# Expert half tiles of a hybrid trunk: products with the high part of the weights first, the low part last, the output copies moved into the next expert, and constant products in the attention heads

### Which function is being tuned?

```python
def moe_swiglu(h, router, e_gate, e_up, e_down):
    logits = (h @ router).astype(jnp.float32)
    top_vals, top_idx = lax.top_k(logits, TOP_K)
    gates = jax.nn.softmax(top_vals, axis=-1)
    combine = jnp.sum(jax.nn.one_hot(top_idx, N_EXPERTS, dtype=jnp.float32) * gates[..., None],
                      axis=-2).astype(h.dtype)
    y = jnp.zeros_like(h)
    for e in range(N_EXPERTS):
        y = y + combine[..., e:e + 1] * swiglu(h, e_gate[e], e_up[e], e_down[e])
    return y
```

### Which lines change?

Three things. In each half tile of an expert, the four (gate, up) or the two pairs (down) of products with the high part of the weights and of the tokens come first, after a wait for the high part alone; then those with the low part of the tokens; then, after a wait for the low part of the weights, those with that part. The number of products is the same. The loop over experts is turned by one: expert 0 is written out ahead of it, its body holds an odd expert and the next even one (three times, experts 1 to 6), and expert 7 is written out behind it; the copies of the sums to `ye` are done by ScalarE in the next expert, behind the high part of that expert's half tile 2 (the last expert's at its end). In the attention loop of layer 0, `keep_busy(3, 3)` in steps 1 to 3 and `keep_busy(9, 3)` in steps 4 to 6 put 36 products of constants into bank 3:

```diff
--- before.py
+++ after.py
@@ -517,11 +517,11 @@
         def all_experts(engine, r, expert):
 
             base = 0 if r is None else r * (NE // 2)
+            expert(r, base, 0, 0, False)
             with engine.Fori(0, NE // 2 - 1) as i:
-                for q in range(2):
-                    expert(r, i if r is None else base + i, q, i * 2 + q, False)
-            for q in range(2):
-                expert(r, base + (NE // 2 - 1), q, NE - 2 + q, q == 1)
+                for q in (1, 2):
+                    expert(r, (i if r is None else base + i) + q // 2, q % 2, i * 2 + q, False)
+            expert(r, base + (NE // 2 - 1), 1, NE - 1, True)
 
         def wait_split_input(engine, n):
 
@@ -952,10 +952,20 @@
                 act.wait_ge(xTe_ready, passed(pair, q, KD * ahead + 4 * b + 4, KD))
                 act.activation(x_hi[:, 4 * b:4 * b + 4, :], xT[:, 4 * b:4 * b + 4, :], ACT.Copy).then_inc(xhi_ready, 1)
 
+            def evict_outputs(pair, q):
+
+                act.wait_ge(ysum_done, passed(pair, q, 1, 1))
+                act.wait_ge(ye_stored, passed(pair, q, 16, 16))
+                act.activation(ye[0:CAP, 0:512], ps[2][0:CAP, :], ACT.Copy).then_inc(ye_left, 1)
+                act.activation(ye[0:CAP, 512:1024], ps[3][0:CAP, :], ACT.Copy).then_inc(ye_right, 1)
+
             def expert(r, pair, q, e, final):
+                first_of_round = type(e) is int and e == 0
                 for u in range(2 * NT):
                     if u + SPLITS - 1 < 2 * NT or not final:
                         hi_expert(pair, q, u + SPLITS - 1)
+                    if u == 0 and not first_of_round:
+                        evict_outputs(pair - (1 - q), 1 - q)
                     kind, g = order[u // 2]
                     if kind == 0 and u % 2:
                         act.wait_ge(g_done, passed(pair, q, g + 1, GROUPS))
@@ -973,10 +983,8 @@
                         gathered_gain(pair, q, 1, (u - U_GATHER) // 2)
                     if u in (U_NEXT + 1, U_NEXT + 3) and not final:
                         gathered_hi(pair, q, 1, (u - U_NEXT) // 2)
-                act.wait_ge(ysum_done, passed(pair, q, 1, 1))
-                act.wait_ge(ye_stored, passed(pair, q, 16, 16))
-                act.activation(ye[0:CAP, 0:512], ps[2][0:CAP, :], ACT.Copy).then_inc(ye_left, 1)
-                act.activation(ye[0:CAP, 512:1024], ps[3][0:CAP, :], ACT.Copy).then_inc(ye_right, 1)
+                if final:
+                    evict_outputs(pair, q)
 
             def one_round(r):
                 first = 0 if r is None else r * (NE // 2)
@@ -1694,6 +1702,8 @@
                     for c in range(NC4):
                         last = pe.matmul(ps[3][:, 0:T], ch_mean[:, :], conv[:, c, :], start=(c == 0), stop=(c == NC4 - 1))
                     last.then_inc(ln_mean, 1)
+                if 1 <= i < 7:
+                    keep_busy(3 if i < 4 else 9, 3)
                 if 1 <= i <= H:
                     turn_probs(i - 1)
                 if i >= 2:
@@ -1880,9 +1890,9 @@
             def expert(r, pair, q, e, final):
                 for u in range(2 * NT):
                     if u < 2:
-                        pe.wait_ge(xlo_ready, passed(pair, q, u + 1, 2))
+                        pe.wait_ge(xhi_ready, passed(pair, q, u + 1, 2))
                     kind, g = order[u // 2]
-                    pe.wait_ge(lo_ready, passed(pair, q, 2 * RING + u + 1, 2 * NT))
+                    pe.wait_ge(hi_ready, passed(pair, q, u + 1, 2 * NT))
                     if kind < 2:
                         w = [v[:, u % SPLITS, :].rearrange("p (k n) -> p k n", k=KD // 2) for v in (w_hi, w_lo)]
                         o = ps[up_bank(g) if kind else g % 2][:, :]
@@ -1893,28 +1903,35 @@
                                 pe.wait_ge(htok_ready, passed(pair, q, g, GROUPS))
                         if kind == 0 and g > 1 and u % 2 == 0:
                             pe.wait_ge(htok_ready, passed(pair, q, g - 1, GROUPS))
-                        for kk in range(KD // 2):
-                            k = (u % 2) * (KD // 2) + kk
+                        ks = [(u % 2) * (KD // 2) + kk for kk in range(KD // 2)]
+                        for kk, k in enumerate(ks):
                             last = pe.matmul(o, x_hi[:, k, :], w[0][:, kk, :], start=(k == 0), stop=False)
                             if kk == 0:
                                 last.then_inc(split_used, 1)
-                            pe.matmul(o, x_hi[:, k, :], w[1][:, kk, :], start=False, stop=False)
-                            last = pe.matmul(o, x_lo[:, k, :], w[0][:, kk, :], start=False, stop=(k == KD - 1))
+                        if u < 2:
+                            pe.wait_ge(xlo_ready, passed(pair, q, u + 1, 2))
+                        for kk, k in enumerate(ks):
+                            pe.matmul(o, x_lo[:, k, :], w[0][:, kk, :], start=False, stop=False)
+                        pe.wait_ge(lo_ready, passed(pair, q, 2 * RING + u + 1, 2 * NT))
+                        for kk, k in enumerate(ks):
+                            last = pe.matmul(o, x_hi[:, k, :], w[1][:, kk, :], start=False, stop=(k == KD - 1))
                         if u % 2:
                             last.then_inc((g_done, u_done)[kind], 1)
                     else:
                         w = [v[:, u % SPLITS, :].rearrange("p (k n) -> p k n", k=CPG // 2) for v in (w_hi, w_lo)]
                         if u % 2 == 0:
                             pe.wait_ge(hlo_ready, passed(pair, q, g + 1, GROUPS))
-                        for kk in range(CPG // 2):
-                            f = (u % 2) * (CPG // 2) + kk
-                            rows = slice(f * P, (f + 1) * P)
-                            first, last_f = g == 0 and f == 0, g == GROUPS - 1 and f == CPG - 1
-                            for a, b, st, en in ((h_hi, 0, first, False), (h_hi, 1, False, False), (h_lo, 0, False, last_f)):
+                        for n, (a, b) in enumerate(((h_hi, 0), (h_lo, 0), (h_hi, 1))):
+                            if n == 2:
+                                pe.wait_ge(lo_ready, passed(pair, q, 2 * RING + u + 1, 2 * NT))
+                            for kk in range(CPG // 2):
+                                f = (u % 2) * (CPG // 2) + kk
+                                rows = slice(f * P, (f + 1) * P)
+                                first, last_f = g == 0 and f == 0 and n == 0, g == GROUPS - 1 and f == CPG - 1
                                 for half in range(2):
                                     last = pe.matmul(ps[2 + half][:, :], a[:, g % 2, rows], w[b][:, kk, half * 512:(half + 1) * 512],
-                                                     start=st, stop=en)
-                                    if kk == 0 and a is h_hi and b == 0 and half == 0:
+                                                     start=first, stop=last_f and n == 2)
+                                    if n == 0 and kk == 0 and half == 0:
                                         last.then_inc(split_used, 1)
                         if last_f:
                             last.then_inc(ysum_done, 1)
```

### Where does the old version spend its time?

The page is one execution under the profiler, slowest core; times in us unless marked ns, Lnnn a source line. Parts: engine busy times, 40 slices in busy tenths (PEclk is TensorE's granted clock), DMA queues, the critical chain, the costliest instruction groups (busy, mean ns, idle before and its releaser), DMA issues.

```text
span 1468.8 us, 18722 instructions
## 1 busy us (share of the span) xinstructions
PE 1423.6 (97%) x7312; PEld 1195.8 (81%) x7312; DVE 1143.9 (78%) x955; ACT 957.0 (65%) x845; POOL 63.4 (4%) x96
## 2 busy tenths in 40 slices
PE   7999999999999999999999999999999999999997
PEld 7967999988877888888778888878888888888775
DVE  5895555545765888888888888878888889889996
ACT  4434443434653777877777777787787777777674
POOL 5000000003001100000000000000000000001100
PEclk9988999999999999999999999999999999999999
DMA  9611555558634899999989999999999999999980
GB/s 273 220 59 58 170 175 174 202 183 320 213 115 188 316 409 400 365 389 373 380 344 375 384 368 375 390 338 373 375 369 399 371 385 371 376 384 370 409 311 31
DMA packets 156767, 443.56 MB, mean 302 GB/s; under 512 B 7840, under 2 KB 44920, under 8 KB 156680
## 3 DMA queue, kind: packets, MB, share of 16 engines
q1 hardware_dynamic: 152040, 425.47, 76.8%
q0 software_dynamic: 4496, 16.32, 2.9%
q10 hardware_dynamic: 144, 0.52, 0.1%
HBM read 427.02 MB, written 15.27 MB: 301 GB/s over the span
## 4 chain that ended last, share of the span: by engine, by line
PE 88%; DVE 6%; ACT 3%; issue 2%; DMA 1%; SPq 0%; POOL 0%; POOLq 0%; ACTq 0%; DVEq 0%
PE bank L1915 20%; PE bank L1898 13%; PE bank L1902 13%; PE bank L1901 13%; PE bank L1571 8%; PE bank L1573 8%; PE bank L1572 8%; PE bank L1927 2%; DVE work L1114 1%; DVE w_lo L1357 1%; ACT w_hi L941 1%; DVE l_w L1051 1%; DMA ring<-in_l_w_in_dram 1%; ACT l_w L767 1%; PE bank L1866 0%
## 5 line engine op out<-in xcount | busy, mean ns | idle before, releaser
L1357 DVE TENSOR_TENSOR w_lo<-ring,w_hi 128x2048 fp32r<-128x2048 f32 x336 | 767.8, 2290 | 121.2 <-ACT w_hi L941 121.2
L941 ACT ACTIVATE w_hi<-ring 128x2048 fp32r<-128x2048 f32 x336 | 643.9, 1918 | 140.9 <-PE bank L1898 90.2
L1898 PE MATMUL bank<-w_hi,x_hi 128*128 128x512 f32 x896 | 355.0, 396 | 9.9 <-issue 6.7
L1902 PE MATMUL bank<-w_hi,x_lo 128*128 128x512 f32 x896 | 349.5, 390 | 0.0
L1901 PE MATMUL bank<-w_lo,x_hi 128*128 128x512 f32 x896 | 348.9, 389 | 0.0
L1051 DVE TENSOR_TENSOR l_w<-ring,l_w 128x2048 fp32r<-128x2048 f32 x62 | 142.0, 2291 | 113.8 <-ACT l_w L767 113.6
L1898 PEld LDWEIGHTS bank<-w_hi,x_hi 128*128 128x128 f32 x896 | 168.3, 188 | 43.2 <-DVE w_lo L1357 5.7
L1901 PEld LDWEIGHTS bank<-w_lo,x_hi 128*128 128x128 f32 x896 | 168.5, 188 | 38.4 <-issue 5.6
L1902 PEld LDWEIGHTS bank<-w_hi,x_lo 128*128 128x128 f32 x896 | 168.2, 188 | 36.0
L767 ACT ACTIVATE l_w<-ring 128x2048 fp32r<-128x2048 f32 x62 | 118.5, 1913 | 67.0 <-PE bank L1571 54.7
L1571 PE MATMUL bank<-n_hi,l_w 128*128 128x256 f32 x544 | 153.1, 281 | 2.5 <-DVE n_lo L1043 1.8
(11 more groups left out here) (311 smaller groups left out, 1268.1 us busy)
## 6 DMA issues: line engine op xcount, KB each, us to landing
ring<-in_l_e_gate_dram SPq DMA_DIRECT2D x56, 2048.0 KB, 9.9
ring<-in_l_e_up_dram SPq DMA_DIRECT2D x56, 2048.0 KB, 9.9
ring<-in_l_e_down_dram SPq DMA_DIRECT2D x56, 2048.0 KB, 10.3
ring<-in_l_w_in_dram SPq DMA_DIRECT2D x12, 1024.0 KB, 8.6
ring<-in_l_w_gate_dram SPq DMA_DIRECT2D x11, 1024.0 KB, 5.2
ring<-in_l_w_up_dram SPq DMA_DIRECT2D x11, 1024.0 KB, 7.8
ring<-in_l_w_in_dram SPq DMA_DIRECT2D x5, 2048.0 KB, 10.0
ring<-in_l_w_down_dram SPq DMA_DIRECT2D x5, 2048.0 KB, 7.8
```

Source lines behind the costliest of these rows:

```text
L941: act.activation(split_view(w_hi, u), unit_view(s, u), ACT.Copy).then_inc(hi_ready, 1)
L1357: dve.tensor_tensor(split_view(w_lo, u), unit_view(s, u), split_view(w_hi, u).bitcast(F32), ALU.subtract).then_inc(lo_ready, 1)
L1898: last = pe.matmul(o, x_hi[:, k, :], w[0][:, kk, :], start=(k == 0), stop=False)
L1902: last = pe.matmul(o, x_lo[:, k, :], w[0][:, kk, :], start=False, stop=(k == KD - 1))
```

### What were the times without the change?

| | before |
|---|---|
| time, median of 3 runs | 1471.09 us |
| profiled execution: its own time / its span | 1470.46 us / 1468.8 us |
| TensorE (PE) busy | 1423.6 us (97%) |
| VectorE (DVE) busy | 1143.9 us (78%) |
| ScalarE (ACT) busy | 957.0 us (65%) |
| share of TensorE in the chain that ended last | 88% |
| mean DMA rate over the span | 302 GB/s |
| mean granted TensorE clock | 0.992 |

### What was predicted before the run?

TensorE was taken to bound the experts, with only its idle time to win. Order of products 3.5, moved copies 0.5 and constant products 2.5 made 6.5 us off 1471.09, so 1464.5 us, range 1459 to 1470.

### Did it help?

The changed kernel takes 1457.84 us (median of 4 runs, 1457.09 to 1458.54). The kernel before, run beside it, takes 1473.57 us (median of 4, 1470.92 to 1477.88). The forecast took the kernel before at 1471.09 us, the median of fewer runs; against that time the changed kernel is 13.3 us faster. The two profiled executions differ by 13.4 us of span (1468.8 and 1455.4 us), since the profiled execution of before (1470.46 us) was its fastest.

The account below looks back on a forecast made before the run.

Parts of the forecast that it names:

- What bounds the experts: Experts: TensorE is the bound, 48 products in 10.88 us; order and a satisfied extra wait cost nothing.
- the one on the loop's jumps back: Expert loop: 6.7 us of TensorE issue read as the jump back; stays, less 0.5 us, with two jumps still.
- The strongest way named for a slower time: Loop's new entry adds about 3.5 us fetch stall, constants delay heads, waits given back: about 1475 us; slower 0.03.
- The order of the products: Experts: high part first gives 8 products, 1.8 us, before the low part is needed; 3.5 of 4.7 us won.
- The constant products in the attention heads: Attention, layer 0: constant products hold the clock; 3.5 us with 7 chances in 10, so 2.5 us.
- the stretch of 8.53 us: Attention, 109.63 to 118.16 us, nearly all TensorE: shrinks towards 4.3 us if the clock holds.
- their own cost: Attention: the 36 constant products take at most 5.4 us at full clock, mostly hidden as VectorE sets the pace before.
- the term of 2.5 us: Attention: gain counted in the sum for the constant products, 3.5 us with 7 chances in 10.
- the discount for the clock: Attention: 7 chances in 10 given to the 3.5 us from constant products, which lowered it to 2.5 us.
- Copying an expert's sums in the next expert: Expert loop: ScalarE no longer copies sums beside the jump back, taking 0.5 us off TensorE's issue time.

Follow-up runs that it names:

- the moved kernel: The kernel before with 17 transposes of the identity added at TensorE's very start, moving the expert loop's first instruction on by 33 instructions; 1468.83 us, ratio 0.9968.

### Why was the prediction wrong?

The forecast was 1464.5 us, 1459 to 1470; the kernel takes 1457.84. The direction was right and the sum (6.5 us) too small by more than half. Of the 9.1 us between the two gains, 2.5 us are the kernel before, whose median was 1473.57 us beside the changed one and 1471.09 us when the forecast was made.

What bounds the experts: right. TensorE does 48 products in 10.88 us before and after, and the additional wait in each half tile costs nothing.

The step that failed is the one on the loop's jumps back. It said that the 6.7 us of TensorE's issue time would stay, less 0.5 us, since there are still two jumps back over a body of the same size. Issue fell to 2.5 us, and a jump back from 4.27 and 3.91 us to 1.54 and 1.56. The cause is the position of the loop's first instruction in the blocks in which TensorE's code is fetched, which every part that adds or removes TensorE code ahead of the loop moves (here the constant products, and the expert written out ahead of the loop). The kernel before had one stall at the jump and a second one 12 products behind it (2.68 and 2.48 us), where its first block of code ended; in the changed kernel the first block holds enough products, and the second stalls are gone. With nothing but 15 transposes at TensorE's start, which put the loop of the changed kernel back at the position of before modulo 256 instructions, a second stall of 2.2 us came back 12 products behind each jump and the kernel took 1464.34 us, 6.5 us more (at most 1.1 of them from the transposes). With 25 transposes the stall came after three products, lasted 4.30 us, and the kernel took 1470.89 us: most of the gain was gone, with every intended part of the change in place. The kernel before, with nothing but 17 transposes there (33 instructions), took 1468.83 us, 5.1 us less. This one cause, which the forecast had at nothing, is worth about 5.4 us of the 15.7 (6.5 less 1.1); the two traces give 5.1 us.

The table has all eight traces, two jumps each. The second column counts TensorE's instructions from the loop's first one to the next block's end, taken at 195 modulo 256, where the stalls put it; the cost of the jumps is the time over a boundary between experts without a jump. Transposes are added at TensorE's start.

| kernel | to the block's end | first stalls, us | second stalls, us | both jumps cost, us | time, us |
|---|---|---|---|---|---|
| before | 29 | 0.84, 0.70 | 2.68, 2.48 | 8.2 | 1473.57 |
| before, new order of products alone | 29 | 0.85, 1.25 | 3.04, 2.25 | 10.1 | 1467.27 |
| before, constant products alone | 141 | 1.92, 1.27 | none | 5.6 | 1466.60 |
| before, 17 transposes | 252 | 2.30, 2.56 | none | 7.3 | 1468.83 |
| changed | 58 | 1.22, 1.25 | none | 3.1 | 1457.84 |
| changed, without constant products | 202 | 0.92, 1.75 | none | 3.2 | 1461.13 |
| changed, 15 transposes | 29 | 1.53, 1.07 | 2.24, 2.23 | 9.8 | 1464.34 |
| changed, 25 transposes | 9 | 1.34, 0.94 | 4.30, 4.30 | 16.7 | 1470.89 |

The strongest way named for a slower time, a further fetch stall at the loop's new entry, did not come: the boundary there takes 85.34 us, and others without a jump 85.21 to 85.31 us.

The order of the products was forecast at 3.5 us, taken from 4.7 us of waits for low parts. The mechanism is right and the size was off. Alone it made the kernel 6.3 us faster (1467.27 us), and by marks in the traces it wins 1.5 us at the start of the experts, 3.5 us from the end of expert 6 on and about 0.4 us at each boundary before. The rows of waits gave 4.7 us of direct waiting, and did not show the 0.4 us at each boundary; the runs do not show what makes these up.

The constant products in the attention heads were forecast at 3.5 us with 7 chances in 10, so 2.5 us. With them the granted clock is 1.00 where it was 0.50 from 100 to about 118 us, and the stretch of 8.53 us that the forecast saw shrinking towards 4.3 us takes 4.42. But their own cost was mis-sized. The forecast had at most 5.4 us for 36 products, mostly hidden. The program makes two matmuls of each (72 in all), they take 8.0 us, and the stretch begins 1.5 us later because of them, so that of 4.1 us won by the clock some 2.6 are left. With the constant products alone the products behind the stretch start 2.5 us sooner than before (119.34 against 121.88 us). Without them the changed kernel takes 1461.13 us, 3.3 us more, of which the traces show 2.3 there. That the term of 2.5 us came near is luck: the discount for the clock, which held, stood in for the cost that was left out.

Copying an expert's sums in the next expert was forecast at 0.5 us, and was not run alone. What the order of products (6.3), the constants (3.3) and the position (5.4) leave of the 15.7 us is 0.7 us, for these copies and for whatever else the turned loop does, and that is within the spread of the runs. That the change took ScalarE's two table loads of 1.28 us out of the loop body is seen in the traces; that it brought time is not shown.

What stays open is the length of the first stall, at the jump itself. It lies between 0.70 and 2.56 us in the 16 jumps of the table; at one and the same distance of 29 instructions it goes from 0.70 to 1.53 us, and it is longest (2.30 and 2.56 us) where the loop begins just behind a block's end. No run here tells what sets it. It also leaves one gain in part unexplained: the kernel before with 17 transposes is 5.1 us faster by the medians, and its one trace shows 0.9 us of that at the jumps.

### What carries over to other kernels?

A stall put down to issue a fixed number of instructions behind a loop's jump back is worth a look at where the loop starts in the code: 49 instructions more ahead of it, most of them hidden where the engine waits anyway, took this kernel from 1457.8 to 1470.9 us. A change that adds or removes code ahead of a hot loop is therefore to be compared at more than one position before its gain is put down to what it does. And a wait can be moved behind work that does not need it: a low part of the weights that came late cost nothing once eight products stood ahead of its wait. Work that is put in to keep a clock up has a price of its own, which is to be counted in matmuls as the trace counts them.

### What did the runs show of the hardware?

- The block of code behind the one that a jump back leads to came 5.25 to 6.0 us after TensorE's first product, in the eight jumps with a second stall. The Trainium skill, page "Runtime: NRT & Kernel Launch", section "Instruction fetch mechanics", has prefetch sequential and fetching mostly hidden; here it is hidden only if the first block holds that long (58 instructions and more ahead of the block's end did, 29 and 9 did not).
- A stall of TensorE can cost twice. Behind the two of 4.30 us, and behind four of 1.92 to 3.04 us, the granted clock fell (windows of 5 us show 0.58 to 0.79), and behind the 4.30 us four products took 1.71 instead of 0.91 us for some 4 us; behind the 2.68 us of the kernel before it stayed at 1.00.
- With 72 short matmuls among the heads' work (87 to 112 us) the granted clock stayed at 1.00 where it was 0.50 without them. They cost time too: 0.11 us each, 8.0 us in all, and TensorE came 1.5 us later to the stretch in which it then won 4.1 us at the full clock.
- The profile can name a producer that is not the cause: at the jumps of the moved kernel it named VectorE's `w_lo` and `x_lo` for 2.3 and 2.6 us in which the product had all that it needed. What the first product behind the wait reads, and when that was done, decides.
